# Turned tiles set one by one between the quarters of Winograd products

**Profiler page.** How to read it: one execution, slowest core, us unless ns; L and a number is a source line. 1 busy time by engine, 2 the same in 40 slices (tenths; PEclk the granted TensorE clock), 3 DMA queues, 4 the chain that set the end, 5 groups by cost and what they waited for, 6 DMA issues and landing times.

```text
span 3391.6 us, 40080 instructions
## 1 busy us (share of the span) xinstructions
PE 3236.4 (95%) x14200; PEld 2568.6 (76%) x14248; DVE 2445.2 (72%) x3632; ACT 1673.5 (49%) x2290; POOL 1002.5 (30%) x592
## 2 busy tenths in 40 slices
PE   7999999996899999989998999999999999999998
PEld 5788878874566666667887788887788888888887
DVE  5899999966666666446665799999888888343344
ACT  5669898215566676663222344444544444311211
POOL 1012232324566666650021134442233331000000
PEclk9999999997999999999999999999999999999999
DMA  6423333453232221035565332233222223533522
GB/s 173 60 75 100 97 109 100 130 167 97 74 84 64 59 65 49 7 111 194 177 248 174 113 104 102 100 122 132 97 91 75 94 87 133 193 109 112 174 98 95
DMA packets 219185, 376.78 MB, mean 111 GB/s; under 512 B 30573, under 2 KB 119933, under 8 KB 211182
## 3 DMA queue, kind: packets, MB, share of 16 engines
q1 hardware_dynamic: 217934, 369.86, 34.6%
q0 software_dynamic: 1056, 4.36, 0.3%
HBM read 276.24 MB, written 97.80 MB: 110 GB/s over the span
## 4 chain that ended last, share of the span: by engine, by line
PE 62%; DVE 6%; ACT 3%; issue 3%; DMA 2%; POOL 1%; SPq 1%; POOLq 0%; DVEq 0%; ACTq 0%
PE rs_ps L88 16%; PE rs_ps L89 15%; PE rs_ps L90 15%; PE rs_ps L2016 2%; PE rs_ps L2043 2%; PE rs_ps L2017 2%; PE rs_ps L1972 2%; PE rs_ps L2045 2%; PE rs_ps L2044 2%; PE rs_ps L2019 1%; PE rs_ps L2021 1%; PE rs_ps L2022 1%; DMA m_xp<-x 1%; DMA m_pr<-in_w_pb_dram 1%; DVE m_sg L1618 1%
## 5 line engine op out<-in xcount | busy, mean ns | idle before, releaser
L88 PE MATMUL rs_ps<-m_xh,m_uh 128*128 128x512 f32 x1344 | 526.8, 392 | 0.2 <-DVE m_ul L1666 0.2
L90 PE MATMUL rs_ps<-m_xh,m_ul 128*128 128x512 f32 x1344 | 524.8, 390 | 0.0
L89 PE MATMUL rs_ps<-m_xl,m_uh 128*128 128x512 f32 x1344 | 524.7, 390 | 0.0
L1160 POOL TENSOR_TENSOR plo<-pf,phi 128x1024 fp32r<-128x1024 f32 x168 | 401.7, 2393 | 266.5 <-ACT phi L1271 260.8
L88 PE MATMUL frt_acc<-frt_xh,frt_wh 128*128 128x512 f32 x864 | 338.8, 392 | 8.8 <-issue 4.5
L89 PE MATMUL frt_acc<-frt_xl,frt_wh 128*128 128x512 f32 x864 | 338.0, 391 | 0.0
L90 PE MATMUL frt_acc<-frt_xh,frt_wl 128*128 128x512 f32 x864 | 337.7, 391 | 0.0
L88 PE MATMUL rs_ps<-m_wh,m_hh 128*128 128x512 f32 x768 | 299.0, 389 | 1.4 <-DVE m_hl L1725 1.2
L90 PE MATMUL rs_ps<-m_wh,m_hl 128*128 128x512 f32 x768 | 298.8, 389 | 0.0
L89 PE MATMUL rs_ps<-m_wlo,m_hh 128*128 128x512 f32 x768 | 298.8, 389 | 0.0
L88 PEld LDWEIGHTS rs_ps<-m_xh,m_uh 128*128 128x128 f32 x1344 | 253.8, 189 | 52.9 <-DVE m_ul L1666 0.6
(11 more groups left out here) (289 smaller groups left out, 7429.7 us busy)
## 6 DMA issues: line engine op xcount, KB each, us to landing
m_ur<-in_w_up_dram SPq DMA_DIRECT2D x48, 1024.0 KB, 6.1
m_wr<-in_w_down_dram SPq DMA_DIRECT2D x60, 512.0 KB, 4.8
zt<-frt_out SPq DMA_DIRECT2D x108, 256.0 KB, 4.5
frt_wr<-in_w_main_dram SPq DMA_DIRECT2D x51, 512.0 KB, 4.1
ht<-m_cg SPq DMA_DIRECT2D x48, 512.0 KB, 3.4
m_hr<-ht SPq DMA_DIRECT2D x96, 256.0 KB, 3.4
m_raw<-zt SPq DMA_DIRECT2D x64, 256.0 KB, 4.0
m_sg<-zt SPq DMA_DIRECT2D x64, 256.0 KB, 4.2
```

Of the source, the lines that this page charges most:

```text
L88: pe.matmul(out, ahi, bhi, start=first, stop=False)
L89: pe.matmul(out, ahi, blo, start=False, stop=False)
L90: return pe.matmul(out, alo, bhi, start=False, stop=last)
L1160: pool.tensor_tensor(plo[:, k % PS, :], pf[:, k % PS, :], f32(phi[:, k % PS, :]), ALU.subtract).then_inc(S["pl"], 1)
```

**Starting point.**

| what | value |
|---|---|
| median of 3 runs | 3387.13 us (3385.55 to 3394.36) |
| the profiled execution's own time | 3393.38 us |
| its span | 3391.6 us |
| TensorE busy (matmul) | 3236.4 us, 95% |
| VectorE busy | 2445.2 us, 72% |
| ScalarE busy | 1673.5 us, 49% |
| share of TensorE in the chain that ended last | 62% |
| window 1894.7 to 1928.0 (first unit) | TensorE busy 27.87 of 33.30 us, granted clock 0.95 |
| window 2350.5 to 2425.0 (pass boundary) | TensorE busy 62.38 of 74.50 us, granted clock 0.93 |
| window 1945.0 to 1964.0 (an ordinary unit) | TensorE busy 19.00 of 19.00 us, granted clock 1.00 |

**Computes.**

```python
def conv_ffn(x, w_up, conv_w, conv_b, w_down):
    s_len = x.shape[1]
    u = x @ w_up
    up = jnp.pad(u, ((0, 0), (CONV_W - 1, 0), (0, 0)))
    c = conv_b + sum(up[:, j:j + s_len] * conv_w[j] for j in range(CONV_W))
    gte, val = c[..., :D_FF], c[..., D_FF:]
    return (jax.nn.gelu(gte) * val) @ w_down
...
        x = layer_norm(ALPHA * x + mix, ln1_g[l], ln1_b[l])
        ffn = conv_ffn(x, w_up[l], conv_w[l], conv_b[l], w_down[l])
        x = layer_norm(ALPHA * x + ffn, ln2_g[l], ln2_b[l])
```

**Patch.** Before, TensorE turned two or four tiles in a row behind a whole product. After, a product can take a factor along and sets one of its tiles behind each of its quarters; the sign that the product is done is given before the fourth tile. At the first unit the first product now waits for all residuals (`rd1` at `NB`), where it waited for all but two. At the boundary the factors go to other products, and the rounding and subtracting of their tiles move in the orders of ScalarE and VectorE; one convolution goes back ahead of the first subtraction there. The orders of ScalarE and VectorE at the first unit stay.

```diff
--- before.py
+++ after.py
@@ -1461,13 +1461,14 @@
                     high(r + 1, 0)
                 if r == NS - 1:
                     high_x(1, 1, 0)
+                centre(r - 1, 1)
+                if r == NS - 1:
+                    high_x(1, 1, 1)
                 elif r == NS:
                     high_x(1, 6, 0)
-                centre(r - 1, 1)
                 if r < NK:
                     keep_fifth(r)
                 if r == NS - 1:
-                    high_x(1, 1, 1)
                     high_x(1, 2, 0)
                 elif r == NS:
                     high_x(1, 6, 1)
@@ -1854,15 +1855,13 @@
                     sum_values(r - 1)
                 if r > 1:
                     value(r - 2)
-                if r != NS - 1:
-                    conv(r - 1, 0)
-                if r == NS:
-                    low_x(1, 5, 0)
+                conv(r - 1, 0)
                 if r < NK:
                     low(r, 6)
                 if r == NS - 1:
                     low_x(1, 0, 0)
-                    conv(r - 1, 0)
+                elif r == NS:
+                    low_x(1, 5, 0)
                 if r < NK:
                     sum_first(r)
                 if r == NS - 1:
@@ -1873,8 +1872,6 @@
                     sum_values(r - 1)
                 if r == NS - 1:
                     low_x(1, 1, 0)
-                elif r == NS:
-                    low_x(1, 6, 0)
                 if more:
                     low(r + 1, 1)
                     low(r + 1, 0)
@@ -1883,22 +1880,23 @@
                     low_x(1, 1, 1)
                     low_x(1, 2, 0)
                 elif r == NS:
+                    low_x(1, 6, 0)
                     low_x(1, 6, 1)
                 if more:
                     low(r + 1, 3)
                 if r == NS - 1:
                     low_x(1, 2, 1)
-                    low_x(1, 3, 0)
                 if more:
                     low(r + 1, 2)
                 if r < NK:
                     sum_middle(r)
                 if r == NS - 1:
+                    low_x(1, 3, 0)
                     low_x(1, 3, 1)
-                    low_x(1, 4, 0)
                 if more:
                     low(r + 1, 4)
                 if r == NS - 1:
+                    low_x(1, 4, 0)
                     low_x(1, 4, 1)
                 if r == NK - 1:
                     low_down(0)
@@ -2073,12 +2071,17 @@
                 elif p == 0 and r == 2:
                     pe.wait_ge(T["rd1"], NB)
                 for b in (2 * half, 2 * half + 1):
-                    n = TB * i + b
-                    if n >= 3:
-                        pe.wait_ge(T["xld"], n - 2)
-                    for j in range(4):
-                        last = pe.transpose(ps[:, turn_bank(n), j * P:(j + 1) * P], xw[:, i % 2, b, j * P:(j + 1) * P], ident[:])
-                    last.then_inc(T["tr"], 1)
+                    turn_tile(p, r, b)
+
+            def turn_tile(p, r, b):
+                i, n = 7 * p + r, TB * (7 * p + r) + b
+                if b == 0:
+                    pe.wait_ge(T[f"rl{i % 2}"], 16 * (i // 2 + 1))
+                if n >= 3:
+                    pe.wait_ge(T["xld"], n - 2)
+                for j in range(4):
+                    last = pe.transpose(ps[:, turn_bank(n), j * P:(j + 1) * P], xw[:, i % 2, b, j * P:(j + 1) * P], ident[:])
+                last.then_inc(T["tr"], 1)
 
             def products(u):
                 q, m = u // KT, u % KT
@@ -2106,7 +2109,7 @@
                     if k == KT - 1:
                         last.then_inc(T["mo"], 1)
 
-            def product(k, j):
+            def product(k, j, turned=None):
                 p = k // NS
                 pe.wait_ge(T["uld"], 7 * k + rank[j] + 1)
                 if k % NS == 0:
@@ -2120,7 +2123,10 @@
                 for kk in range(4):
                     last = split3(pe, ps[:, seat(k, j), :], uh[n][:, kk, :], ul[n][:, kk, :], xh[j][:, kk, :], xl[j][:, kk, :],
                                   kk == 0, kk == 3)
-                last.then_inc(T["pm"], 1)
+                    if kk == 3:
+                        last.then_inc(T["pm"], 1)
+                    if turned:
+                        turn_tile(*turned, kk)
 
             def term(n, j, first_one, last_one):
                 b, ch = divmod(j, 2)
@@ -2153,30 +2159,14 @@
                 for k in range(KT):
                     mix(q, 1, k)
             pe.wait_ge(T["rd1"], NB - 2)
-            product(0, 0)
-            turn(0, 2, 0)
-            turn(0, 2, 1)
-            product(0, 1)
-            turn(0, 3, 0)
-            turn(0, 3, 1)
-            product(0, 2)
-            turn(0, 4, 0)
-            turn(0, 4, 1)
-            product(0, 3)
-            turn(0, 5, 0)
-            turn(0, 5, 1)
-            product(0, 4)
-            turn(0, 6, 0)
-            turn(0, 6, 1)
+            pe.wait_ge(T["rd1"], NB)
+            for j in range(5):
+                product(0, j, (0, j + 2))
             product(0, 5)
             for k in range(1, NK):
-                after = {NS - 1: {0: ((0, 0),), 1: ((0, 1),), 6: ((1, 0),), 2: ((1, 1), (2, 0)), 3: ((2, 1), (3, 0)), 4: ((3, 1), (4, 0)),
-                                  5: ((4, 1),)},
-                         NS: {0: ((5, 0),), 1: ((5, 1),), 6: ((6, 0),), 2: ((6, 1),)}}.get(k, {})
+                beside = {NS - 1: {1: (1, 0), 6: (1, 1), 3: (1, 2), 4: (1, 3), 5: (1, 4)}, NS: {0: (1, 5), 2: (1, 6)}}.get(k, {})
                 for j in (0, 1, 6, 2, 3, 4, 5):
-                    product(k - 1 if j == 6 else k, j)
-                    for r, half in after.get(j, ()):
-                        turn(1, r, half)
+                    product(k - 1 if j == 6 else k, j, beside.get(j))
             product(NK - 1, 6)
             for q in range(NH):
                 tail = by_bank(q)
```

**Predicted.** TensorE was taken to bound both stretches, busy or waiting for a bank with a turned tile. Estimated losses of 3 us at the first unit and 3 us at the boundary made +6 us: 3393 us, expected between 3382 and 3401.

**Effect.** The edit cost 0.59% of the run time.

The change makes the kernel slower: 3405.2 us median (3401.64 to 3417.22, 5 runs) against 3385.55 us (3380.3 to 3394.36, 5 runs), a ratio of 1.0059 with a 95% interval of 1.004 to 1.0077, about 20 us.

The account below looks back on a forecast made before the run.

Parts of the forecast that it names:

- the main mechanism: Both stretches: each fourth turned tile waits for a bank until ScalarE rounds and VectorE subtracts the tile three before it.
- the waits are moved rather than removed: Both stretches: TensorE's bank waits, 5.4 and 9.2 us before, mostly move to other places; the prize was 14.6 us.
- the fourth tiles of factors 2, 4, 5 and 6 wait behind the copy or sum of the product just ended: First unit: four waits through copy or sum, rounding and subtraction, 2.07 us each, 8.3 us against 5.4.
- the first product starts 1.4 us later: First unit: the first product waits for the last residual, ending at 1896.19, where it began at 1894.77; 1.4 us more.
- the sum for the first unit: First unit: 8.3 us of waits against 5.4, plus 1.4 us, less about 1.4 us; an estimated 3 us lost.
- a slow clock: First unit: about 1.4 us taken off the loss, for a slow clock that had followed the longest wait.
- the first wait: Boundary: a fourth tile's wait of 4.67 us grows to 6.5 us, two convolution passes standing ahead of the subtraction.
- a net loss of 3 us: Boundary: the longer wait and later fourth tiles' waits, with some old waits vanishing, lose an estimated 3 us.
- later fourth tiles wait for sums of just-finished products: Boundary: fourth tiles after the first again wait for such sums; no size given for each.
- The way to the other side: Both stretches: tiles cleared while quarters run, no fourth tile waits, all 14.6 us goes, 3373 us; chance of faster 0.13.
- the turns cost the same at other places: Both stretches: the same transposes run, only at other places, so the turns themselves stay; no gain or loss given.

**Why the prediction was wrong.**

The prediction forecast 3393 us, 6 us more than before, in a range of 3382 to 3401 us, with 65% for no more than 0.3% either way and 22% for slower. The kernel took 3405.2 us, about 20 us more and a ratio of 1.0059: the direction and the main mechanism were right, the size was three times too small.

Two stretches carry the change, and a tile is a turned piece of a factor that lies in a PSUM bank until ScalarE has rounded and VectorE has subtracted it. The first unit, in which factors 2 to 6 are turned beside five products, took 30.8 us before and 42.1 us after; the boundary between the two passes took 57.6 and 65.5 us.

The main cause of the slowdown is that TensorE was made to set tiles earlier while ScalarE and VectorE still began with them only after other work that stood ahead in their programs: mostly the copy or sum of the product that had just ended, at some tiles a norm, a convolution or the rests of weights. Three banks hold turned tiles, so three tiles lay untouched, and the fourth, in the order of TensorE's program, stopped the next product. From the end of the first product to the start of the second is 2.48 us in both kernels; before, three of the four tiles (1.47 us) ran inside that time, after they lie ahead of it, so the product is 1.4 us longer and nothing is saved behind it. That this is the cause was shown by changing only the order on the other two engines: with the same splits and the first half of a factor rounded or subtracted ahead of the copy or sum, the first unit took 35.1 us instead of 42.1, and with the like at the boundary and its convolution put back that stretch took 52.5 us instead of 65.5 and the whole kernel came to a ratio of 1.001 to the kernel before (0.9997 to 1.0023). The waits account for 16.5 of the 19.2 us that the two stretches lost, a lower clock goes with the rest.

The Trainium skill, page "PSUM — Partial Sum Buffer", section "Engine vs sequencer instructions", says that the queues of ScalarE and VectorE are strictly first in, first out, and that matmuls start and complete in program order. The trace agrees: ScalarE stood idle until 1903.04, ahead of the copy of the first product, though all three tiles that it had to round next had been set by 1902.3.

Point by point:

- That the waits are moved rather than removed, and that the fourth tiles of factors 2, 4, 5 and 6 wait behind the copy or sum of the product just ended, was right in the main. The four were put at 2.07 us each, 8.3 us; they measured 1.90, 1.90, 2.73 and 2.55 us, 9.1 us. That of factor 5 has a second cause that the prediction did not name: VectorE reached its subtraction only behind a norm and the rests of two weights, and with the rounding moved ahead of the copy this wait did not fall but measured 3.36 us.
- That the first product starts 1.4 us later because it waits for all residuals was right: it waited 1.36 us.
- The step that failed is the sum for the first unit, "this stretch loses an estimated 3 us". The first unit lost 11.3 us. The sum took the other waits as gone and a slow clock as saved. Instead the fourth tile of factor 3 waited 1.45 us for a sum of the product just ended, and a norm on VectorE made a wait of 1.23 us, together 2.7 us; the load of the last factor, issued behind the store of a norm that ran late, made one of 2.51 us, which the sum did not have at all; and the clock gave nothing back: its mean fell from 0.94 to 0.91, and the time outside the waits grew by 1.1 us where 1.4 us was counted as saved. These terms (2.7, 2.5 and 2.5 us) and the 0.8 us of the first point make up what was missing between 3 and 11.3 us.
- At the boundary the first wait was put at 6.5 us, by the convolution that now stands ahead, and it measured 6.87 us; with the convolution put back it was 4.63 us. But "a net loss of 3 us" was too little: the boundary lost 7.9 us. Four more fourth tiles waited 2.78, 2.55, 3.39 and 2.73 us, 11.5 us together, against 4.5 us of tile waits behind the first one and one of 2.9 us for a load before; and the time outside the waits grew by 1.6 us, at a mean clock of 0.86 instead of 0.91. The prediction said that later fourth tiles wait for sums of just-finished products and gave them no sizes; two did (2.78 and 2.55 us), ahead of the other two VectorE also had a convolution to do.
- The way to the other side, all 14.6 us of waits for banks gone because the tiles are cleared while the quarters run, did not come about, but it points at what was missing. With the other two engines' orders changed, the boundary was 5.1 us shorter than before; the first unit stayed 4.2 us longer. No run changed these orders without splitting the products, so how much of the 5.1 us the splits give is open.
- That the turns cost the same at other places was right as far as was measured: with 32 more breaks between matmuls and transposes, a product and its four tiles took 4.51 us split in quarters and 4.72 us in one piece, each without its waits.

**What to carry to other kernels.**

Setting work earlier on one engine helps only if the engines that clear its buffers also take it up earlier: with an in-order program on each engine, look at what stands ahead of the clearing work in those programs, and at whether it waits for the very product that the early work was hidden in. Before pulling a wait apart, ask what ran in its shadow; here three tiles (1.47 us) had cost nothing there. When waits are counted, count them tile by tile through all the engines and the load queue, since a delay on VectorE came back as a late load.

**What the runs showed of the hardware that was not expected.**

Some waits repeat to hundredths of a microsecond: the first wait of the boundary was 6.87 us in the changed kernel, with its first unit put back, and with its rounding moved ahead at the first unit, while whole runs of the changed kernel differed by 16 us.

The granted clock did not follow from the length of the last wait alone. After the wait of 2.78 us at the boundary of the changed kernel the next matmuls ran at the higher level, and after that of 2.51 us for the load they started 0.43 us apart, at the lower one (1.2 GHz); ahead of the latter lay another wait of 2.73 us, with one tile and one quarter of a product between them. The kernel with the rounding ahead at the first unit had fewer waits than the changed kernel (8.2 against 15.6 us) and a lower mean clock in that stretch (0.85 against 0.91), so a part of what it saved in waits went there: 7.4 us less waiting made the stretch 7.0 us shorter.

The Trainium skill, page "TensorE: Matmul & The Clock Gate", section "Wait — 56ns, not 53.3ns?", gives 426.7 ns from start to start for 512 columns at 1.2 GHz and 215.7 ns at 2.4 GHz. The trace agrees at the lower level (0.43 us); at the higher one it differs and shows 0.23 us, which is the figure that holds for this kernel.
